# ConvFFN up-projection in blocks of 512 columns, with the conv tail carried to the next tile by Pool

**Trace summary.** One profiled execution on the slowest core, in us unless ns is written; L12 is line 12 of the kernel. 1 busy time (PEld: TensorE's weight loads), 2 busy tenths in 40 slices (PEclk: granted clock), 3 DMA queues, 4 the chain that ended last, 5 costly groups with the idle time before them and its releaser, 6 DMA issues.

```text
span 3005.1 us, 63535 instructions; the slowest of 8 cores (2996.6 to 3005.1 us)
## 1 busy us (share of the span) xinstructions
PE 2927.6 (97%) x23656; PEld 2096.5 (70%) x23656; DVE 1866.2 (62%) x2725; ACT 1455.5 (48%) x2084; POOL 708.7 (24%) x1023
## 2 busy tenths in 40 slices
PE   5999989999999999998999999999999999999998
PEld 3666667767768768676676666756686786776875
DVE  1554556657657558565666676666585675775764
ACT  3544544535436336352555546565363463553643
POOL 1221123213214123132010101024232332322322
PEclk8999999999999999999999999999999999999999
DMA  9788671110210211374122121259412021021011
GB/s 174 169 175 194 165 177 49 64 71 26 74 67 19 78 43 50 95 159 99 62 74 86 64 87 70 79 118 183 87 57 78 22 71 71 15 85 62 25 57 43
DMA packets 119565, 258.84 MB, mean 86 GB/s; under 512 B 11488, under 2 KB 57824, under 8 KB 119136
## 3 DMA queue, kind: packets, MB, share of 16 engines
q1 hardware_dynamic: 57024, 205.23, 19.7%
q0 software_dynamic: 62240, 49.55, 12.4%
HBM read 237.19 MB, written 67.11 MB: 101 GB/s over the span
## 4 chain that ended last, share of the span: by engine, by line
PE 95%; DMA 2%; ACT 1%; issue 1%; DVE 1%; POOL 0%; ACTq 0%; DVEq 0%; POOLq 0%; SPq 0%
PE ps L669 41%; PE ps L683 20%; PE ps L1084 7%; PE ps L1076 7%; PE ps L353 4%; PE ps L342 4%; PE ps L379 3%; PE ps L1110 3%; PE ps L1144 2%; PE ps L96 2%; DMA big<-a_w_in 1%; ACT big L1203 1%; PE ps L1116 1%; DMA big<-hin 1%; PE ps L367 0%
## 5 line engine op out<-in xcount | busy, mean ns | idle before, releaser
L669 PE MATMUL ps<-big 128*128 128x258 bf16 x11264 | 1244.9, 273 | 3.9 <-DVE big L486 3.8
L669 PEld LDWEIGHTS ps<-big 128*128 128x128 bf16 x11264 | 1095.5, 97 | 154.0 <-issue 4.5
L718 ACT ACTIVATE big<-ps,big 128x512 f32<-128x512 f32 x704 | 545.2, 775 | 693.3 <-PE ps L669 690.0
L840 POOL TENSOR_TENSOR big<-big 128x512 bf16<-128x512 f32 x352 | 448.9, 1276 | 1010.3 <-ACT big L725 1010.3
L683 PE MATMUL ps<-big 128*128 128x512 bf16 x2816 | 615.1, 379 | 0.0
L777 DVE SCALAR_TENSOR_TENSOR big<-ps,big 128x512 f32<-128x512 f32 x704 | 527.0, 749 | 129.2 <-ACT big L718 109.8
L780 DVE SCALAR_TENSOR_TENSOR big<-ps,big 128x512 f32<-128x512 f32 x704 | 528.5, 751 | 75.4 <-DVE big L777 2.7
L683 PEld LDWEIGHTS ps<-big 128*128 128x128 bf16 x2816 | 274.3, 98 | 322.0
L1203 ACT ACTIVATE big<-ps 128x512 bf16<-128x512 f32 (+2 forms) x368 | 289.1, 818 | 293.7 <-PE ps L1110 256.8
L788 DVE TENSOR_TENSOR big<-ps,big 128x1024 f32<-128x1024 f32 x64 | 78.4, 1225 | 446.7 <-PE ps L683 374.4
L142 ACT ACTIVATE big<-big 128x1024 bf16<-128x1024 f32 x192 | 202.0, 1053 | 286.3 <-DVE big L788 275.3
(11 more groups left out here) (70 smaller groups left out, 1848.7 us busy)
## 6 DMA issues: line engine op xcount, KB each, us to landing
big<-hmid SPq DMA_DIRECT2D x192, 512.0 KB, 3.9
hmid<-big SPq DMA_DIRECT2D x96, 512.0 KB, 2.9
big<-hin SPq DMA_DIRECT2D x64, 512.0 KB, 7.1
big<-f_w_in POOLq DMA_DIRECT2D x43, 512.0 KB, 14.0
hout<-big SPq DMA_DIRECT2D x32, 512.0 KB, 2.6
big<-f_w_down POOLq DMA_DIRECT2D x22, 512.0 KB, 37.9
big<-a_w_in POOLq DMA_DIRECT2D x4, 1024.0 KB, 27.7
big<-w_kv POOLq DMA_DIRECT2D x4, 1024.0 KB, 15.2
```

What stands on the lines that cost most here:

```text
L669: ins = e.matmul(out, lhsT=self.up_weight(j, half, k), rhs=self.hnT[:, k, blk * 256:blk * 256 + 258], start=(k == 0), stop=(k == 7))
L718: e.activation(out=self.halves(acc), in_=self.shifted(t, j, half, 2), func=AF.Identity, scale=self.cw[:, f, 2:3], bias=self.cw[:, f, 3:4]) ...
L840: e.tensor_tensor(out=self.gated[:, j, :], in0=self.accG[n % 3], in1=self.accU[n % 3], op=ALU.mult).then_inc(self.s_prod, 1)
```

**Timings so far.**

| | us |
|---|---|
| time before, median of 3 runs | 3007.96 |
| profiled execution | 3006.67 |
| its span on the slowest core | 3005.1 |
| busy: TensorE matmul | 2927.6 (97%) |
| busy: TensorE weight load | 2096.5 (70%) |
| busy: VectorE | 1866.2 (62%) |
| busy: ScalarE | 1455.5 (48%) |
| busy: Pool | 708.7 (24%) |
| chain that ended last: L669 (up) | 41% of the span |
| chain that ended last: L683 (down) | 20% of the span |

**Reference program.**

```python
def conv_ffn(h, w_in, conv_w, conv_b, w_down):
    a = h @ w_in
    C = a.shape[-1]
    a = lax.conv_general_dilated(
        a, conv_w[:, None, :].astype(a.dtype), window_strides=(1,),
        padding=[(CONV_WIDTH - 1, 0)], dimension_numbers=('NWC', 'WIO', 'NWC'),
        feature_group_count=C) + conv_b
    up, gate = jnp.split(a, 2, axis=-1)
    return (jax.nn.silu(gate) * up) @ w_down

# reference(): per layer
#   layer 0: h = h + gmlp_mixer(rmsnorm(h), ...)
#   layer 1: h = h + chunk_attention(rmsnorm(h), k, v, ...)
#   both:    h = h + conv_ffn(rmsnorm(h, f_norm_g[l]), f_w_in[l], f_conv_w[l], f_conv_b[l], f_w_down[l])
# last:      rmsnorm(h, final_norm_g)
```

**Modification.**

- An up block is one matmul of 512 columns per k and half, with no halo. One ring unit (two banks) now holds both halves of one feature.
- The accumulator is `[2, 514]` per feature. The taps are added at a shift of the output: tap 1 into columns 1 to 512, tap 0 into 2 to 513. Columns 512 and 513 then hold what the tile gives to the first two tokens of the next.
- Pool adds the kept tail of the tile before to columns 0 and 1 (`pool_carry`), keeps this tile's tail by feature in `carry`, and clears columns 512 and 513 (`pool_clear`). In Pool's queue `pool_carry` of feature j stands ahead of `pool_prod` of j-1, and `pool_clear` of j behind it. Silu waits for the carry in tiles that do not start a sequence.
- The halo copy and its semaphore are gone. Some buffers move by 64 bytes, and `pool_zero` clears the tails once per layer.

```diff
-        self.accU = [c.at(acc + 2048 * i, [TT], F32) for i in range(3)]
-        self.accG = [c.at(acc + 6144 + 2048 * i, [TT], F32) for i in range(3)]
-        self.hnT = c.at(rows.hnT_at, [8, TT + 2], BF16)
+        self.acc = [c.at(acc + 2 * 4 * (TT + 2) * i, [2, TT + 2], F32) for i in range(3)]
+        self.carry = c.carry
+        self.hnT = c.at(rows.hnT_at, [8, TT], BF16)
...
-                ring.use(self.s_s0, 2 * (22 * t + j) + 1, self.l, "up", t, j, 0)
-                ring.use(self.s_s0, 2 * (22 * t + j) + 2, self.l, "up", t, j, 1)
+                ring.use(self.s_s0, 2 * (22 * t + j) + 2, self.l, "up", t, j)
...
+    def up_bank(self, t, j, half):
+        return self.core.bank(2 * self.ring.unit(self.l, "up", t, j) + half)
+
+    def starts(self, t):
+
+        return t % (SEQ // self.TT) == 0
+
+    def carries(self, t, j):
+
+        return 22 * sum(1 for s in range(t) if not self.starts(s)) + (0 if self.starts(t) else j + 1)
+
+    def is_kept(self, t):
+        return t + 1 < self.NTL and not self.starts(t + 1)
+
+    def keeps(self, t, j):
+
+        return 22 * sum(1 for s in range(t) if self.is_kept(s)) + j + 1
...
             e.wait_ge(*self.win_first[j])
+        u = self.ring.pe_wait(e, self.l, "up", t, j)
         for half in range(2):
-            u = self.ring.pe_wait(e, self.l, "up", t, j, half)
-            for blk in range(2):
-                out = self.core.bank(2 * u + blk, 258)
-                for k in range(8):
-                    ins = e.matmul(out, lhsT=self.up_weight(j, half, k), rhs=self.hnT[:, k, blk * 256:blk * 256 + 258],
-                                   start=(k == 0), stop=(k == 7))
+            for k in range(8):
+                ins = e.matmul(self.core.bank(2 * u + half), lhsT=self.up_weight(j, half, k), rhs=self.hnT[:, k, :],
+                               start=(k == 0), stop=(k == 7))
             ins.then_inc(self.s_up, 1)
...
         e.wait_ge(self.s_up, 2 * n + half + 1)
         if half == 0 and n >= 3:
             e.wait_ge(self.s_prod, n - 2)
-        e.activation(out=self.halves(acc), in_=self.shifted(t, j, half, 2), func=AF.Identity,
+        e.activation(out=self.acc[n % 3][:, half, 0:512], in_=self.up_bank(t, j, half), func=AF.Identity,
                      scale=self.cw[:, f, 2:3], bias=self.cw[:, f, 3:4]).then_inc(self.s_ident, 1)
 
     def act_silu(self, e, t, j):
         n = t * 22 + j
-        acc = self.accG[n % 3]
-        e.wait_ge(self.s_s0, 2 * n + 2)
+        acc = self.acc[n % 3][:, 1, 0:512]
+        if self.starts(t):
+            e.wait_ge(self.s_s0, 2 * n + 2)
+        else:
+            e.wait_ge(self.s_carried, self.carries(t, j))
         e.activation(out=acc, in_=acc, func=AF.Silu).then_inc(self.s_silu, 1)
...
-            if t + 1 < self.NTL:
-                self.dve_halo(e, t + 1)
...
-    def dve_halo(self, e, t, free=None):
-
-        if free is not None:
-            e.wait_ge(*free)
-        if t >= 1:
-            e.wait_ge(self.s_up, 44 * t)
-        if t % (SEQ // self.TT) == 0:
-            e.memset(self.hnT[:, :, 0:2], 0.0).then_inc(self.s_halo, 1)
-        else:
-            e.wait_ge(self.rows.s_hnT, self.base + 4 * t)
-            e.tensor_copy(out=self.hnT[:, :, 0:2], in_=self.hnT[:, :, self.TT:self.TT + 2]).then_inc(self.s_halo, 1)
-
-    def dve_hnT(self, e, t, p, u):
+    def dve_hnT(self, e, t, p, u, free):
         for sub in range(2):
-            self.dve_hnT_block(e, t, 2 * p + sub, 2 * u + sub)
-
-    def dve_hnT_block(self, e, t, b, bank):
-        e.wait_ge(self.s_halo, t + 1)
+            self.dve_hnT_block(e, t, 2 * p + sub, 2 * u + sub, free)
+
+    def dve_hnT_block(self, e, t, b, bank, free):
+        e.wait_ge(*free)
         e.wait_ge(self.rows.s_T, self.base + 4 * t + b + 1)
-        self.core.dve_gain_copy(e, self.hnT[:, :, 2 + b * 128: 2 + (b + 1) * 128], bank,
+        self.core.dve_gain_copy(e, self.hnT[:, :, b * 128:(b + 1) * 128], bank,
                                 self.gain).then_inc(self.rows.s_hnT, 1)
...
     def dve_taps(self, e, t, j, half):
         n = t * 22 + j
         f = 22 * half + j
-        acc = self.halves((self.accU, self.accG)[half][n % 3])
+        acc = self.acc[n % 3][:, half, :]
+        bank = self.up_bank(t, j, half)
+        if n == 0 and half == 0:
+            e.wait_ge(self.s_tails, 1)
         e.wait_ge(self.s_ident, 2 * n + half + 1)
-        e.scalar_tensor_tensor(out=acc, in0=self.shifted(t, j, half, 1), scalar=self.cw[:, f, 1:2], in1=acc,
+        e.scalar_tensor_tensor(out=acc[:, 1:513], in0=bank, scalar=self.cw[:, f, 1:2], in1=acc[:, 1:513],
                                op0=ALU.mult, op1=ALU.add).then_inc(self.s_s1, 1)
         e.wait_ge(self.s_s1, 2 * n + half + 1)
-        e.scalar_tensor_tensor(out=acc, in0=self.shifted(t, j, half, 0), scalar=self.cw[:, f, 0:1], in1=acc,
+        e.scalar_tensor_tensor(out=acc[:, 2:514], in0=bank, scalar=self.cw[:, f, 0:1], in1=acc[:, 2:514],
                                op0=ALU.mult, op1=ALU.add).then_inc(self.s_s0, 1)
...
+                self.pool_carry(e, t, j)
                 if j >= 1:
                     self.pool_prod(e, t, j - 1)
+                self.pool_clear(e, t, j)
...
+    def pool_zero(self, e):
+
+        for acc in self.acc:
+            ins = e.memset(acc[:, :, 512:514], 0.0)
+        ins.then_inc(self.s_tails, 1)
+
+    def pool_carry(self, e, t, j):
+
+        n = t * 22 + j
+        acc = self.acc[n % 3]
+        e.wait_ge(self.s_s0, 2 * n + 2)
+        if not self.starts(t):
+            e.wait_ge(self.s_kept, self.keeps(t - 1, j))
+            e.tensor_tensor(out=acc[:, :, 0:2], in0=acc[:, :, 0:2], in1=self.carry[(t - 1) % 2][:, j, :, :],
+                            op=ALU.add).then_inc(self.s_carried, 1)
+        if self.is_kept(t):
+            if t >= 2 and not self.starts(t - 1):
+                e.wait_ge(self.s_carried, self.carries(t - 1, j))
+            e.tensor_copy(out=self.carry[t % 2][:, j, :, :], in_=acc[:, :, 512:514]).then_inc(self.s_kept, 1)
+
+    def pool_clear(self, e, t, j):
+        if self.is_kept(t):
+            e.wait_ge(self.s_kept, self.keeps(t, j))
+        e.memset(self.acc[(t * 22 + j) % 3][:, :, 512:514], 0.0)
...
-        e.tensor_tensor(out=self.gated[:, j, :], in0=self.accG[n % 3], in1=self.accU[n % 3],
+        e.tensor_tensor(out=self.gated[:, j, :], in0=self.acc[n % 3][:, 1, 0:512], in1=self.acc[n % 3][:, 0, 0:512],
                         op=ALU.mult).then_inc(self.s_prod, 1)
```

More of the change, by code:

```diff
@@ L27 @@
 ZONE_W = 0
-ZONE_X = ZONE_W + 22 * 4096
-ZONE_D = ZONE_X + 6 * 4096 + 8256
+ZONE_X = ZONE_W + 22 * 4096 + 64
+ZONE_D = ZONE_X + 6 * 4096 + 8192
 ZONE_G = ZONE_D + 45056
-ZONE_C = ZONE_G + 34816
+ZONE_C = ZONE_G + 34816 + 64
 class Core:
@@ L46, in __init__ @@
         self.cw = [self.const([44, 4], F32) for _ in range(2)]
+        self.carry = [self.const([22, 2, 2], F32) for _ in range(2)]
         self.g_a = self.const([8], F32)
@@ L441, in dve @@
             elif t + 2 == self.NTL:
-                f0.dve_halo(e, 0, (self.s_V, 2 * self.NTL))
-                f0.dve_hnT(e, 0, 0, self.ring.unit("T", t + 2))
+                f0.dve_hnT(e, 0, 0, self.ring.unit("T", t + 2), (self.s_V, 2 * self.NTL))
             else:
-                f0.dve_hnT(e, 0, 1, self.ring.unit("T", t + 2))
+                f0.dve_hnT(e, 0, 1, self.ring.unit("T", t + 2), (self.s_V, 2 * self.NTL))
             if t + 1 < self.NTL:
@@ L527, in pool @@
         e.wait_ge(self.s_O, 2 * self.NTL)
+        f0.pool_zero(e)
         for q in range(8, 11):
@@ L577, in __init__ @@
             at = ([ZONE_G + 4096 * q for q in range(5)] + [ZONE_W + 4096 * q for q in range(12)]
-                  + [ZONE_G + 22528 + 4096 * q for q in range(3)] + [ZONE_W + 15 * 4096, None])
-            gated, acc = ZONE_W + 16 * 4096, ZONE_W + 12 * 4096
+                  + [ZONE_G + 22528 + 4096 * q for q in range(3)] + [ZONE_W + 15 * 4096 + 64, None])
+            gated, acc = ZONE_W + 16 * 4096 + 64, ZONE_W + 12 * 4096
         self.piece = [None if a is None else c.at(a, [8, 256], BF16) for a in at]
-        self.split = [c.at(ZONE_G + 20480, [8, 128], BF16), c.at(ZONE_W + 88064, [8, 128], BF16)] if l == 1 else None
+        self.split = [c.at(ZONE_G + 20480, [8, 128], BF16), c.at(ZONE_W + 88064 + 64, [8, 128], BF16)] if l == 1 else None
         self.Wd = c.at(ZONE_D, [22, 1024], BF16)
         self.gated = c.at(gated, [22, TT], BF16)
-        self.accU = [c.at(acc + 2048 * i, [TT], F32) for i in range(3)]
-        self.accG = [c.at(acc + 6144 + 2048 * i, [TT], F32) for i in range(3)]
-        self.hnT = c.at(rows.hnT_at, [8, TT + 2], BF16)
+        self.acc = [c.at(acc + 2 * 4 * (TT + 2) * i, [2, TT + 2], F32) for i in range(3)]
+        self.carry = c.carry
+        self.hnT = c.at(rows.hnT_at, [8, TT], BF16)
         self.cw = c.cw[l]
@@ L594, in __init__ @@
         self.s_wd = c.sem(n + "wd_in")
-        self.s_halo = c.sem(n + "halo")
+        self.s_tails = c.sem(n + "tails_zeroed")
```

(10 more changed lines are left out.)

**Predicted.** The prediction took TensorE to bound the ConvFFN stages: 3008 us, less 23 for the up blocks, plus 19 for the down block's stall, with the deeper PSUM ring worth nothing, gave 3004 us. It forecast 3003 us, range 2984 to 3015.

**After the run.** The edit hardly moved the run time (-0.39%).

| | before | after |
|---|---|---|
| time, undisturbed runs, us | 3004.2 to 3008.0 | 2993.7 to 2995.0 |
| profiled execution, us | 3006.67 | 2993.74 |
| its span on the slowest core, us | 3005.1 | 2992.2 |

The ratio of after to before is 0.9961, with a 95% interval of 0.9947 to 0.9974: 11.7 us faster (8 to 16). Forecast were 3003 us and a gain of 4 to 5 us; the time lies in the range, but the gain is more than twice what was forecast. Some executions of either kernel ran with a lower granted clock on four or more cores and took up to 3570.7 us; these disturbed ones are left out of all ratios and ranges.

The account below looks back on a forecast made before the run.

Parts of the forecast that it names:

- the sum: Whole kernel: 3008 us less 23 for the up blocks plus 19 for the stall gives 3004 us.
- The deeper PSUM ring: Up block: TensorE four features ahead instead of two, worth nothing, as it hardly waits, 3.9 us in all.
- the stall of the down block behind Pool's product: Each tile's end: down waits for product 19 behind feature 20's last tap, 1.1 to 1.3 us, 18 to 20 in all.
- the bound: ConvFFN stages: bound by TensorE, going from up to down and back without a gap; VectorE and ScalarE follow.
- the gain of the up block: Up block: 352 matmuls of 512 columns take 76.00 us, 1.44 us less a tile; 23 us over 16 tiles.
- the last two products: Tile's end: Pool's last two products have another 8 us behind 40 matmuls, so they stall nothing.
- The add and the copy: Pool's carry at the tile's end: two small operations ahead of the product, some 0.2 us each.
- the steps to Pool and to TensorE: Tile's end: 0.14 us from the last tap to Pool, some 0.1 us from the product to TensorE.
- the last tap: VectorE's last tap of feature 20: ends at 969.18, where TensorE started down at 969.95 before the change.
- The forecast chain: Tile's end: last tap, 0.14 us to Pool, add, copy, 1.28 us product, 0.1 us to TensorE; down starts about 971.1.

**Why the gain was more than twice the forecast.**

**The cause of the measured gain.** The change made the kernel 11.7 us faster (ratio 0.9961), mainly because its 16 up blocks each take 1.47 us less on TensorE, and because the stall that it brings takes back only part of that. On the slowest cores the traces give three terms. The up blocks take 23.5 us less: 16 tiles of 1.47 us (77.44 us from start to start before, 75.97 us where the down block doesn't wait). A new stall at the tile ends gives back 15.0 us: 12.4 us of idle and 16 tails of 0.16 us. And at the first up block a wait of 3.8 us is gone, with 2.9 us that the lower clock cost behind it: 6.7 us. Together that is 15.2 us; the spans differ by 12.9 us (3005.1 and 2992.2). Two stretches went the other way: the first up block started 1.4 us later (418.24 against 416.79), and at the end of the kernel the last residual addition waited 1.6 us for the load of its rows, where before it had waited for TensorE alone. Some 0.7 us gained elsewhere makes up the rest; why these differ was not looked into. The third term depends on the core: over all eight, the first up block cost 3.7 us more than a later one on average, which with the two other terms makes 12.2 us, and the mean of the eight spans fell by 11.0 us.

**The steps that failed.** Two terms of the sum were wrong, and they err the same way. The deeper PSUM ring was put at nothing; the wait that it covers cost 6.7 us on the slowest core before, and 3.7 us of waiting came back when the ring alone was put back. And the stall of the down block behind Pool's product was put at 19 us and measured 15.0 us. The rest of the forecast, the bound and the gain of the up block, held.

**Where the kernel is bound: right.** TensorE went without a gap from up to down and back, so a shorter up block was worth what it saved. It was 97% busy before and after.

**The up block: right in size (23 us forecast, 23.5 measured).** The gain of the up block was priced by the pitch of like matmuls in the trace, 110.0 ns for 258 columns and 215.9 ns for 512. Counting columns alone would have missed most of it: with each 512-column matmul split into two of 256, the kernel took 3007.3 us against 2994.0, and a matmul 109.2 ns. So the halo columns were worth 9.3 us (704 times 0.82 ns in each of 16 tiles), and the halved number of matmuls 14.2 us; the forecast had put all 23 us down to the halo columns, so it had the size right, and named the smaller part of the cause. The three pitches, 110.0, 109.2 and 215.8 ns, are 2.5 ns each above columns at 2.4 GHz, the level at which the granted clock stood (0.99 over the span). The Trainium skill, "TensorE: Matmul & The Clock Gate", section "Back-to-back issue gap", gives N/2.4 + 2.5 ns for a warm clock, as the gap of a single matmul by itself; the traces agree with that rule to 0.1 ns, in long streams. The same section says that a sustained stream of weight load and matmul reaches about 131 ns at 512 columns; this kernel's streams stay at 215.8 ns, and the measurement decides.

**The stall: right in place and cause, too large in size.** The forecast was that Pool's product of feature 19 would wait behind VectorE's last tap of feature 20, and hold the down block 1.1 to 1.3 us at each of 16 tile ends, 18 to 20 us. It did so at every tile end and nowhere else (16 waits; the last two products stalled nothing), but with 0.64 to 0.86 us of idle and a 0.16 us tail (the end of the last up matmul, which is otherwise covered by the next matmul): 15.0 us. With the product put back ahead of the carry the wait was 0.0 us, up to down took 1.02 us less, and the kernel 2981.4 us. In the kernel before, with only a wait that puts the product behind the taps of the next feature and no carry at all, the down block waited 11.0 us, and 8.1 us with the product as short as in the changed kernel. So it is the place in Pool's queue that made the stall; the small operations added 4.3 us of the 12.4. Three parts of the term were mis-sized:
- The product was put at 1.28 us, as before, and took 1.09 us: 0.19 us at each of 16 tile ends, 3.0 us. The change laid its two operands at other addresses (2056 bytes apart instead of 6144), and those addresses alone, in the kernel before with that added wait, took it from 1274 to 1093 ns. The forecast could not read that from the profile before.
- The add and the copy were put at 0.2 us each, their shown duration. They cost 0.14 us each, since the next Pool instruction starts before the one before ends: 0.12 us a tile end, 1.9 us.
- All 16 tile ends were charged with both. Eight of them start or end a sequence and have only one: 0.64 to 0.73 us of idle there, 0.85 to 0.86 us elsewhere, so 1.1 us less in all. The diff says this, and it was overlooked.

These make 6.0 us. By chance others went against them: the steps to Pool and to TensorE were 0.11 us longer than forecast, and the last tap lay 0.07 us nearer to the end of the up block, 2.9 us in all. The forecast chain of 1.15 us a tile end, 18.4 us, less 6.0 and plus 2.9 us gives 15.3 us.

**The deeper PSUM ring: wrong.** The forecast called it worth nothing, as the up block hardly waits, 3.9 us in all. But 3.9 us is nearly the whole gain that was forecast. On the slowest core it was, but for 0.1 us, one wait, for the last residual of the gMLP phase, whose PSUM unit the fourth half feature of the up block needs. That residual ended 9.1 us after the up block began. The ring of before lets TensorE work 5.3 us (48 matmuls of 258 columns) before it needs the unit; by the same count the deeper ring lets it work 10.4 us (48 of 512 columns), so it covers those 9.1 us. In the changed kernel no core waited. With the ring of before put back into it, the up block waited 3.7 us again on the slowest core, 2.6 us of it for that residual. And the wait cost more than it showed: behind it the granted clock was 0.50 for 5.7 us of work, another 2.9 us. As the metric is the slowest core, the wait counts with what it is there: the three slowest cores before are the three where the lower clock followed it. How much of the 6.7 us the ring itself brought stays open. The load that the residual waits for also came earlier in the run of the changed kernel, where the residual ended after 5.8 us. And with the ring of before put back that kernel took 2997.05 us in one run, 2 to 3 us more, with no lower clock.

**The sum.** Forecast were two terms that nearly cancel, 23 gained and 19 lost, so an error of 4 us in the second is as large as the result, and the term put at nothing, up to 6.7 us, is larger. The forecast time of 3003 us was only 9 us off, and the true gain was still more than twice the forecast one.

**What bounds it now.** TensorE still, which is 97% busy; 12.4 us of its idle time are the down block's wait for Pool. With the product ahead of the carry in Pool's queue this wait is gone, and that kernel took 2979.9 to 2981.5 us.

**What to carry to other kernels.**

When an operation is put into an in-order queue, ask first what it waits for and what stands behind it: here an add of 0.2 us, waiting for the taps of the next feature, held back a product whose input had been ready for 1.7 us, and two lines in the other order gave 12.6 us. Price a matmul by the pitch of the same shape in the trace and not by its columns, and small operations by their distance from start to start and not by their shown length. When two terms of a sum nearly cancel, count how many times each one happens, and put in every wait as large as their difference.

**What the hardware showed beyond that.**

- A Pool multiplication of two fp32 operands of 512 columns takes 1272 to 1276 ns or 1092 to 1094 ns on average, by where the operands lie. It doesn't depend on how VectorE writes its taps beside it: with the new addresses in the kernel before, it took 1093 ns, as in the changed kernel. A shift of one operand by 64 bytes changed nothing.
- The idle time shown for a TensorE wait understates its cost in another way too: each wait at the end of a stream also uncovered the last matmul's tail, here 0.16 us, 2.6 us over 16 waits.
- Where TensorE stood for 3.8 us, the granted clock was at 0.50 when it went on and stayed there for 5.7 us of work; wait and clock cost 6.7 us together. After a wait of 2.62 us at the same place, in another kernel, it was 1.00.
- Shifting VectorE's taps in the output by 4 and 8 bytes instead of in the PSUM input cost nothing: 747 and 751 ns, against 749 and 751 ns.
